# Rope tables beside the out panels of the first layer; heads, last head and VectorE's order at the ups rearranged

## The chip, the cores and the metric

One NeuronCore of a Trainium2 chip runs the whole kernel in one launch. The metric is the device time in microseconds (us); lower is better. Three runs of the kernel before took 1066.48, 1071.78 and 1073.33 us, median 1071.78. The profiled execution took 1071.31 us, with a span of 1069.6 us between its first and last record.

The engines are named PE (TensorE: matmuls; PEld are its weight loads), DVE (VectorE), ACT (ScalarE), POOL (GpSimd) and SP (it only issues the weight transfers). Each runs its own instructions in order and waits on semaphores.

## The reference, cut to what matters

256 tokens of 1024 features go through one layer of a first kind and two layers of a second kind, all in 32-bit floats.

```
# first block
u = rmsnorm(h); u_ssm, q, k, v = split(u @ w_in)
y_ssm  = s5_branch(u_ssm)             # 16 pairs of groups, complex scan over time, gelu, glu
y_attn = stick_breaking(q, k, v)      # 8 heads of 64
gates  = sigmoid(u @ w_gate + b_gate)
merged = g_ssm * (y_ssm @ w_up_ssm) + g_attn * (y_attn @ w_up_attn)
h = h + merged @ w_out
h = h + relu(rmsnorm(h) @ w_ff1)**2 @ w_ff2 ; h = rmsnorm(h)
# second block: ada = silu(c) @ w_ada + b_ada (shift, scale, gate of both layers)
# cos, sin = rope_tables(positions): angle = position * inv_freq, used by both layers
# each layer: wide projection, two convolution branches, attention with rope, merge, w_o, layer norm
```

The rope tables depend on the positions alone, so they may be made anywhere ahead of the second block. The ada vector depends on c alone, and its 24 panels are spread over the kernel.

## The kernel before, in words

Activations lie transposed, features on partitions and 256 tokens along the free axis. Weights come in panels of 128x2048 elements (1 MB). SP loads panel after panel into four raw slots (L743); a slot is free again when its panel has been split, or, for an ada panel, when PE has used it. Each float weight is split in two: ACT copies the raw panel to a rounded `w_hi` (`high_halves`, L924, 1.9 us), and DVE (`low_halves`, L1234, 2.3 us) or POOL (L814, 4.6 us) subtracts to get `w_lo`. There are three slots of each. PE then makes a group of outputs in three passes (`blocks`, L1791): w_hi with the high part of the activations, w_hi with their low part, w_lo with the high part. Groups alternate between two PSUM banks, so group g+2 starts only when DVE or ACT has taken group g out (`take`). A group of a 1024-row panel is 48 matmuls, 5.8 to 5.9 us.

One function, `schedule()`, writes a single list of steps; every engine walks through it and does its own part of each step. So the place of a step in the list sets the order on every engine at once.

**Heads.** For each of the eight stick-breaking heads m, PE does: `stick_fails(m)` (cumulative sums by triangular matrices, L1973 to L1975), `ada_turn`, `stick_scores(m+1)`, `s5_out(m-1)` (L1949), an ada panel (L1812), `bu(2m+2)` (input of a pair of state groups, L1928), a gate panel (L1791) and `stick_out(m-1)` (weights times values, L1992, L1993). In `stick_scores(m+1)` the two score matmuls and the two of `bu(2m+1)` are interleaved:

```
bu_part(2 * hd - 1, 0)
pe.matmul(p_z[:, 0:T], k1[rows, f, 0:P], q1[rows, f, :], ...)
bu_part(2 * hd - 1, 1).then_inc(*event("bu", 2 * hd - 1))
pe.matmul(p_z[:, T:T + P], k1[rows, f, P:T], q1[rows, f, P:T], ...)
```

The score matmuls use 64 rows of the array, those of bu 32, and the half of `stick_out` for one head fills 64 of 128 columns. DVE masks the scores, ACT takes abs, exp and ln, DVE does two `state` steps a head (about 5 us each) and the small steps of the head. POOL makes the tables of waves for `state` and, from the fourth gate panel on, the low halves.

**Ups.** After the heads, ctx (the output of the attention) is split, and up_attn runs in two panels of two groups. Beside it DVE and ACT do the gelu of y (`s5_y`, `s5_gelu`, `s5_gelu_sig`, `s5_gelu_end`), and then glu, two ada panels, two up_ssm panels and four out panels follow. In `panel` DVE first makes all low halves it may run ahead to (`next_splits`), and only then takes the groups of this panel. The sum `merged` is split in four pieces (`split_rows`), and the first out panel waits piece by piece for them.

**ff and rope.** Eight chunks of ff1 and ff2 panels follow, ff2 one chunk behind. After the ff2 panels of the second chunk, DVE clears pads of two convolution buffers, makes rope angles (nine small operations on 64 partitions), waits for three sines of ACT, ends the tables, and scales some columns (`modulate_columns`).

Of the kernel before, what the change touches and what calls it, by code (L numbers as in the profile page):

```python
# [20 lines left out]
P = 128  # L21
T = 256
# [72 lines left out]
def schedule():  # L95
# [86 lines left out]
    for m in range(HEADS):  # L182
# [66 lines left out]
    for n in range(4):  # L249
# [20 lines left out]
    for c in range(chunks + 1):  # L270
# [19 lines left out]
        if c == 2:  # L290
            step("rope_tables")
            step("modulate_columns", 0)
# [151 lines left out]
def build(nc, t, out, marks, dry):  # L444
# [3 lines left out]
    with ctx:  # L448
# [443 lines left out]
        def _(act):  # L892
# [245 lines left out]
            def stick_out(hd, _):  # L1138
                if hd % 2:
                    i = hd // 2  # L1140
                    act.wait_ge(sem("o_stick"), over("o_stick", hd))
                    fn(context1[:, i, :], p_o[:, T * (i % 2):T * (i % 2) + T], ACT.Copy).then_inc(*c.event("ctx", i))

            def rope_tables(_, __):
# [50 lines left out]
            def ln_affine(l, _):  # L1195
                if l < LAYERS - 1:
                    act.wait_ge(sem("u_rows"), over("u_rows", l + 1, 1))
                for j in range(KT):
# [3 lines left out]
                    elif j < ACT_TILES:  # L1202
# [8 lines left out]
                         rope_tables=rope_tables, prescale=prescale, latent_sums=latent_sums,  # L1211
# [7 lines left out]
        def _(dve):  # L1219
# [271 lines left out]
            def stick_weights(hd, _):  # L1491
                dve.wait_ge(sem("fails"), over("fails", hd))
                if hd >= 2:
                    dve.wait_ge(sem("o_stick"), over("o_stick", hd - 2))
# [23 lines left out]
            def panel(p, _):  # L1518
                q = PANELS[p]
                job, l, n, g = q["job"], q["layer"], q["n"], q["g"]  # L1520
                if job != "up_attn":
# [3 lines left out]
                if job in ("up_attn", "up_ssm"):  # L1525
                    for i in range(2):
# [68 lines left out]
            def rope_tables(_, __):  # L1595

                for pad in (apad[:, :, 0:CONV_A - 1], bpad[:, :, 0:CONV_B - 1]):
                    dve.wait_ge(*c.last)
                    dve.memset(pad, 0.0).then_inc(*c.step())
                rows = slice(NOPE, P)  # L1600
                dve.wait_ge(sem("pos_landed"), 3 * 16)
                copy(nmean[rows], pos[rows, :]).then_inc(*c.step())
                ts(nmean[rows], nmean[rows], freq[rows, 0:1], None, ALU.mult).then_inc(*c.step())
                turns(nmean[rows], sin_cos[rows], cos_sin[rows])
                ts(nmean[rows], sin_cos[rows], 0.5, None, ALU.mult).then_inc(*c.event("rope_angle"))
                dve.wait_ge(sem("rope_sines"), over("rope_sines"))
# [134 lines left out]
            def ln_affine(l, _):  # L1741
                if l == LAYERS - 1:
                    before = c.last
                    for j in range(ACT_TILES, KT):
# [7 lines left out]
                         ada_end=ada_end, glu_mul=glu_mul, gate_take=gate_take, modulate=modulate, rope_tables=rope_tables, u2_piece=u2_piece, modulate_columns=modulate_columns,  # L1752
# [8 lines left out]
        def _(pe):  # L1761
# [155 lines left out]
            def bu_ready(r):  # L1917
# [7 lines left out]

            def bu_part(r, comp):
                f, rows = r // FOUR, slice(32 * (r % FOUR), 32 * (r % FOUR) + 32)
                return pe.matmul((p_bu, p_s)[r % 2][:, T * comp:T * comp + T], bt[rows, comp, f, :], ussm[rows, f, :],  # L1928
                                 start=True, stop=True)

            def bu(r, _):
                bu_ready(r)
                bu_part(r, 0)
                bu_part(r, 1).then_inc(*event("bu", r))
# [17 lines left out]
            def stick_scores(hd, _):  # L1952
# [37 lines left out]
            def weighted_values(values, weights, hd):  # L1990
                rows, at = slice(64 * (hd % 2), 64 * (hd % 2) + 64), T * (hd // 2 % 2)
                pe.matmul(p_o[rows, at:at + T], values[:, 0, DH * hd:DH * hd + DH], weights[:, 0:T], start=True, stop=False)  # L1992
# [150 lines left out]
```

## Time and profile before

| | |
|---|---|
| median of three runs | 1071.78 us |
| profiled execution | 1071.31 us |
| its span | 1069.6 us |
| PE busy | 1020.7 us, 95% |
| DVE busy | 696.7 us, 65% |
| ACT busy | 545.7 us, 51% |
| POOL busy | 376.4 us, 35% |
| heads | about 75 to 195 us |
| up_attn, glu, up_ssm | 198 to 238.6 us |
| out panels | 238.7 to 267 us |
| ff panels | 269.7 to 463 us |

Times in the rows are from the start of the span. PE is busy nearly all the time, so what counts are its waits, the length of its work, and the stretches in which its clock is granted at half (the profile's PEclk below 1.00).

### The profile page before, as it was taken

The numbers are of one execution on the slowest core, as the hardware profiler recorded it, in microseconds if no ns is written. First come the engines' busy times: TensorE is split into PE (matmuls) and PEld (weight loads), VectorE is DVE, ScalarE is ACT, GpSimd is POOL, SyncE is SP. The second block draws the span as 40 slices with busy tenths as digits, with TensorE's granted clock in tenths as the row PEclk, the third lists the DMA queues.
The fourth block names the chain that finished last, engine by engine and source line by source line (L and its number), as shares of the span: only waits on it lengthen the run. The fifth ranks groups of instructions, "written<-read, shape, count | busy, mean of one in ns | idle before, by whom it ended". The sixth has DMA issues, their size and how long they took to land.

```text
span 1069.6 us, 19601 instructions
## 1 busy us (share of the span) xinstructions
PE 1020.7 (95%) x8132; PEld 960.3 (90%) x8132; DVE 696.7 (65%) x1052; ACT 545.7 (51%) x631; POOL 376.4 (35%) x159
## 2 busy tenths in 40 slices
PE   7998999889999999999999999999999999999996
PEld 6985777779899999989999999999789999999995
DVE  4958788773435322345977986856449789877563
ACT  5455554744544444446654744644366456446442
POOL 3079673003487888710056530000100456300000
PEclk8998999999999999999999999999899999999998
DMA  8642444664774656553744555554556444564601
GB/s 278 197 159 81 157 157 159 222 212 158 242 231 126 194 193 187 186 175 123 237 129 148 161 175 178 160 195 158 153 163 203 153 130 150 182 192 147 209 19 40
DMA packets 159496, 179.58 MB, mean 168 GB/s; under 512 B 5040, under 2 KB 141744, under 8 KB 159408
## 3 DMA queue, kind: packets, MB, share of 16 engines
q1 hardware_dynamic: 159024, 177.22, 52.0%
q8 instruction: 65, 1.06, 0.4%
q0 software_dynamic: 384, 1.10, 0.3%
q14 instruction: 23, 0.19, 0.1%
HBM read 177.26 MB, written 1.05 MB: 167 GB/s over the span
## 4 chain that ended last, share of the span: by engine, by line
PE 76%; DVE 9%; issue 7%; ACT 5%; DMA 2%; POOL 1%; SPq 0%; DVEq 0%; ACTq 0%; POOLq 0%
PE pg L1791 64%; DVE p_bu L1669 2%; ACT w_hi L924 2%; PE p_s L1874 2%; DVE area L1243 2%; PE p_y L1949 1%; ACT u_hi L899 1%; PE pg L1812 1%; PE p_s L1767 1%; DVE area L1261 1%; PE p_s L1928 1%; DVE rows L1285 1%; DVE area L1247 1%; DMA area<-in_c_state 1%; PE p_bu L1928 1%
## 5 line engine op out<-in xcount | busy, mean ns | idle before, releaser
L814 POOL TENSOR_TENSOR w_lo<-raw,w_hi 128x2048 fp32r<-128x2048 f32 x61 | 285.3, 4688 | 316.9 <-ACT w_hi L924 316.9
L924 ACT ACTIVATE w_hi<-raw 128x2048 fp32r<-128x2048 f32 (+3 forms) x153 | 275.1, 1804 | 67.5 <-PE pg L1791 29.3
L1234 DVE TENSOR_TENSOR w_lo<-raw,w_hi 128x2048 fp32r<-128x2048 f32 (+2 forms) x92 | 190.7, 2084 | 61.0 <-ACT w_hi L924 60.8
L1791 PE MATMUL pg<-u_hi,w_hi 128*128 128x256 f32 x1536 | 213.5, 291 | 16.7 <-ACT u_hi L899 11.0
L1791 PEld LDWEIGHTS pg<-u_hi,w_hi 128*128 128x128 f32 x1536 | 195.9, 193 | 27.2 <-issue 11.4
L1791 PE MATMUL pg<-u_lo,w_hi 128*128 128x256 f32 x1536 | 202.9, 285 | 0.0
L1791 PE MATMUL pg<-u_hi,w_lo 128*128 128x256 f32 x1536 | 200.2, 283 | 0.0
L1791 PEld LDWEIGHTS pg<-u_lo,w_hi 128*128 128x128 f32 x1536 | 194.3, 195 | 0.0
L1791 PEld LDWEIGHTS pg<-u_hi,w_lo 128*128 128x128 f32 x1536 | 191.4, 192 | 0.0
L930 ACT ACTIVATE area<-pg 128x512 f32<-128x512 f32 (+1 forms) x92 | 54.1, 588 | 155.5 <-PE pg L1791 143.6
L1669 DVE SCALAR_TENSOR_TENSOR p_bu<-area,par,p_bu 128x256 f32<-128x256 f32 x232 | 93.9, 483 | 0.8
L1261 DVE TENSOR_TENSOR h<-pg,h 128x512 f32<-128x512 f32 x36 | 24.9, 692 | 60.0 <-PE pg L1791 59.0
L1243 DVE TENSOR_TENSOR area<-area 128x512 f32<-128x512 f32 (+5 forms) x67 | 44.2, 660 | 27.0 <-ACT area L930 24.4
L878 POOL TENSOR_SCALAR area<-h,scale,shift 128x256 f32<-128x256 f32 x8 | 8.1, 1019 | 143.1 <-DVE h L1312 143.1
L899 ACT ACTIVATE area<-area 128x512 f32<-128x512 f32 (+7 forms) x53 | 31.7, 598 | 51.7 <-DVE area L1545 47.4
L1791 PE MATMUL pg<-vb_hi,w_hi 128*128 128x256 f32 x320 | 45.8, 285 | 5.1 <-DVE area L1261 3.1
L1791 PE MATMUL pg<-va_hi,w_hi 128*128 128x256 f32 x288 | 41.9, 286 | 5.3 <-ACT w_hi L924 2.4
L1791 PEld LDWEIGHTS pg<-vb_hi,w_hi 128*128 128x128 f32 x320 | 41.3, 191 | 6.3 <-DVE area L1261 3.5
L1791 PE MATMUL pg<-vb_lo,w_hi 128*128 128x256 f32 x320 | 45.2, 283 | 0.0
L1791 PE MATMUL pg<-vb_hi,w_lo 128*128 128x256 f32 x320 | 45.2, 283 | 0.0
L1791 PEld LDWEIGHTS pg<-va_hi,w_hi 128*128 128x128 f32 x288 | 37.5, 192 | 6.6 <-issue 3.0
L1285 DVE RECIPROCAL rows<-root 128x256 f32<-128x256 f32 x11 | 19.3, 1753 | 36.5 <-ACT root L899 36.2
(221 smaller groups left out, 1343.6 us busy)
## 6 DMA issues: line engine op xcount, KB each, us to landing
raw<-in_w_in SPq DMA_DIRECT2D x68, 1024.0 KB, 5.4
raw<-in_w_ff SPq DMA_DIRECT2D x32, 1024.0 KB, 5.6
raw<-in_w_ada SPq DMA_DIRECT2D x24, 1024.0 KB, 5.3
raw<-in_w_gate SPq DMA_DIRECT2D x8, 1024.0 KB, 7.8
raw<-in_w_o SPq DMA_DIRECT2D x8, 1024.0 KB, 5.2
raw<-in_w_out SPq DMA_DIRECT2D x4, 1024.0 KB, 8.7
raw<-in_w_b_out SPq DMA_DIRECT2D x4, 1024.0 KB, 5.1
raw<-in_w_c_out SPq DMA_DIRECT2D x4, 1024.0 KB, 5.5
```

The costliest lines, as they stand in the source:

```text
L814: pool.tensor_tensor(w_lo[:, s, 0:n], raw[:, r, 0:n], w_hi[:, s, 0:n].bitcast(F32), ALU.subtract).then_inc(sem(f"raw_free{r}"), 1)
L899: return act.activation(out_, in_, func, **kw)
L924: act.activation(dst, src, ACT.Copy).then_inc(*(c.event("w_hi", q["s"]) if i == len(parts) - 1 else c.step()))
L930: act.activation(dst, src, func, **kw).then_inc(*c.bank_free(g))
L1234: ins = dve.tensor_tensor(dst, src, hi.bitcast(F32), ALU.subtract)
L1243: return dve.tensor_tensor(out_, a, b, op)
L1261: dve.tensor_tensor(out_, a, b, op).then_inc(*c.bank_free(g))
L1285: dve.reciprocal(rstd[:, which, :], root[:, which, :]).then_inc(*c.event("rstd", key))
L1669: ins = dve.scalar_tensor_tensor(out=dst, in0=apad[:, j, k:k + T], scalar=w, in1=partial[j], op0=ALU.mult, op1=ALU.add)
L1791: ins = pe.matmul(pg[g % 2][0:m, i * T:i * T + T], w[:, k, a:a + m], x[:, k, :], start=x is x_hi and w is wh and (i, k) == turns[0], stop= ...
L1874: ins = pe.matmul(p_s[:, region * T:region * T + T], ones[:, :], src[:, i, :], start=i == 0, stop=i == KT - 1)
L1928: return pe.matmul((p_bu, p_s)[r % 2][:, T * comp:T * comp + T], bt[rows, comp, f, :], ussm[rows, f, :], start=True, stop=True)
```

## The change

1. `stick_out` handles two heads at once: after `s5_out` of heads 2, 4 and 6 for the pair before, and once after the loop for heads 6 and 7. Its four matmuls alternate between the two column halves, as the context step of the second block does. The wait of DVE's `stick_weights` now names the pair.
2. The matmuls of `bu(2m+1)` are no longer interleaved with the scores; they follow both of them.
3. At the last head, ACT makes the high halves of the second up_attn panel (`high_ahead`) right after the split of ctx, ahead of the gelu's square.
4. In the up_ssm panels DVE makes only the low halves of the panel itself ahead of the takes; those of further panels come after the take and the sum of the first group of the first panel.
5. The rope tables are made at the out panels: angles after out 0, sines after out 1, the end and `modulate_columns(0)` after out 2. Only the clearing of the pads stays in the ff part. The angles also wait for the last `cx`, since their rows are shared with states of the heads.

```diff
-        else:
-            step("bu", 2 * m + 1)
+        step("bu", 2 * m + 1)
         if m:
             step("s5_out", m - 1)
...
+        if m and m % 2 == 0:
+            step("stick_out", m - 2)
         ada_panel(m + 1)
...
-        if m:
-            step("stick_out", m - 1)
-    step("stick_out", HEADS - 1)
+    step("stick_out", HEADS - 2)
     step("ada_turn", 10)
     step("s5_out", HEADS - 1)
     step("split", "ctx")
+    step("high_ahead", count["split"] + 2)
     step("s5_y", WT - 1)
     step("s5_gelu")
     step("table_set", "sigmoid_and_others")
-    step("high_ahead", count["split"] + 2)
     step("s5_gelu_sig")
...
+        if n == 0:
+            step("rope_angles")
         if n == 1:
             step("ada_end", 0)
+            step("rope_half")
+        if n == 2:
+            step("rope_tables")
+            step("modulate_columns", 0)
...
         if c == 2:
-            step("rope_tables")
-            step("modulate_columns", 0)
+            step("pads")
...
# VectorE, panel
-                if job != "up_attn":
+                if job == "up_ssm":
+                    low_halves(first_splits(q["s"] + 1, ahead))
+                elif job != "up_attn":
                     low_halves(next_splits(p, ahead))
...
                             tt(merged[:, a:a + 2, :], merged[:, a:a + 2, :], tmp[:, 0:2, :],
                                ALU.add).then_inc(*c.event("rows", "u1", a // 2))
+                            if n == 0 and i == 0:
+                                low_halves(next_splits(p, ahead))
...
# TensorE, stick_scores
-                if hd:
-                    bu_ready(2 * hd - 1)
-                    bu_part(2 * hd - 1, 0)
                 pe.matmul(p_z[:, 0:T], k1[rows, f, 0:P], q1[rows, f, :], start=True, stop=True)
-                if hd:
-                    bu_part(2 * hd - 1, 1).then_inc(*event("bu", 2 * hd - 1))
                 pe.matmul(p_z[:, T:T + P], k1[rows, f, P:T], q1[rows, f, P:T], start=True, stop=True).then_inc(*event("z", hd))
...
# TensorE, stick_out
-                pe.wait_ge(sem("w_stick"), over("w_stick", hd))
+                pe.wait_ge(sem("w_stick"), over("w_stick", hd + 1))
...
-                weighted_values(v1, stick_w[:, hd % 2], hd).then_inc(*event("o_stick", hd))
+                weighted_pair(v1, stick_w, hd).then_inc(*event("o_stick", hd // 2))
```

## Rows read from the trace of the kernel before

**Rows 1.** First part of the page: busy time, share, instructions
```profile
PE 1020.7 (95%) x8132; PEld 960.3 (90%) x8132; DVE 696.7 (65%) x1052; ACT 545.7 (51%) x631; POOL 376.4 (35%) x159
```

**Rows 2.** Stretches: length, busy PE PEld DVE ACT POOL, PEclk, DMA share, GB/s
```profile
131.20:145.40 14.20, 14.20 (x109) 10.83 (x110) 11.73 (x19) 8.66 (x12) 9.87 (x6) 1.00 0.46 149
145.40:161.30 15.90, 15.90 (x109) 11.40 (x110) 12.20 (x20) 8.10 (x13) 14.33 (x10) 0.89 0.41 132
206.40:211.00 4.60, 4.55 (x25) 4.58 (x26) 4.49 (x4) 1.18 (x2) 0.00 (x0) 0.63 0.73 232
247.40:270.00 22.60, 22.60 (x186) 21.25 (x183) 5.68 (x8) 11.79 (x13) 9.20 (x2) 1.00 0.59 186
340.00:352.00 12.00, 10.05 (x83) 9.78 (x82) 8.64 (x10) 8.69 (x8) 11.29 (x3) 1.00 0.27 90
```

**Rows 3.** Timeline, one head on PE: start, length, engine, line, tiles, count
```profile
156.75 0.65 PE L1992 MATMUL p_o<-area 128*64 128x256 f32 x2
157.55 0.70 PE L1973 MATMUL p_c<-area,ntri 128*128 128x256 f32 x2
...
158.96 0.69 PE L1928 MATMUL p_s<-area 32*128 32x256 f32 x2
...
161.25 0.63 PE L1949 MATMUL p_y<-area 128*32 128x256 f32 x4
```

**Rows 4.** Timeline of PE at head 0, where scores stand alone
```profile
70.67 1.13 PE L1928 MATMUL p_bu<-area 32*128 32x256 f32 x4 [0.32 <-ACT area L899]
71.73 0.70 PE L1963 MATMUL p_z<-area 64*128 64x256 f32 x2
...
72.58 1.21 PE L1791 MATMUL pg<-u_hi,w_hi 128*128 128x256 f32 x8
```

**Rows 5.** Timeline of PE, a pair of heads in the second block
```profile
574.46 0.65 PE L1982 MATMUL p_o<-area 128*64 128x256 f32 x4
...
575.26 0.55 PE L2032 MATMUL p_c<-ident,area 128*128 128x128 f32 x3
```

**Rows 6.** Timeline of DVE: masking of scores, in brackets its idle time before
```profile
131.26 0.56 DVE L1243 TENSOR_TENSOR area<-p_z,neg 128x384 f32<-128x384 f32 x1 [0.53 <-PE p_z L1966]
```

**Rows 7.** Timeline of PE: its wait at head 1
```profile
94.23 0.83 PE L1973 MATMUL p_c<-area,ntri 128*128 128x256 f32 x2 [2.25 <-DVE area L1251]
```

**Rows 8.** Landing of the second up_attn panel, whose transfer is issued at 191.3
```profile
DMA to landing us min/median/max: 5.2/5.2/5.2
```

**Rows 9.** Timeline at up_attn
```profile
199.10 1.06 ACT L899 ACTIVATE area<-area 128x1024 f32<-128x1024 f32 x1 [1.97 <-DVE area L1251]
...
201.47 1.91 ACT L924 ACTIVATE w_hi<-raw 128x2048 fp32r<-128x2048 f32 x1
...
203.41 2.29 DVE L1234 TENSOR_TENSOR w_lo<-raw,w_hi 128x2048 fp32r<-128x2048 f32 x1 [2.00 <-ACT w_hi L924]
...
205.62 1.48 DVE L1261 TENSOR_TENSOR area<-pg,area 128x512 f32<-128x512 f32 x2
...
206.45 1.35 PE L1791 MATMUL pg<-va_hi,w_hi 128*128 128x256 f32 x8 [2.44 <-ACT w_hi L924]
207.20 1.23 DVE L1243 TENSOR_TENSOR area<-area 128x1024 f32<-128x1024 f32 x1
```

**Rows 10.** Timeline at up_ssm and the first out panel
```profile
230.24 0.68 DVE L1261 TENSOR_TENSOR area<-pg,area 128x512 f32<-128x512 f32 x1
...
231.07 1.19 PE L1791 MATMUL pg<-va_hi,w_hi 128*128 128x256 f32 x8 [1.53 <-DVE area L1261]
...
241.53 0.74 PE L1791 MATMUL pg<-u_hi,w_hi 128*128 128x256 f32 x4 [0.78 <-ACT u_hi L899]
```

**Rows 11.** Timeline at the rope tables in the ff part
```profile
333.67 0.63 DVE L1255 CAST rows<-pos 64x256 f32<-64x256 int32 x1
...
340.72 0.69 DVE L1545 SCALAR_TENSOR_TENSOR area<-pg,rows 128x512 f32<-128x512 f32 x1
...
351.83 1.19 PE L1791 MATMUL pg<-vb_hi,w_hi 128*128 128x256 f32 x8 [1.95 <-issue]
```

More of the change, by code:

```diff
@@ L1138, in stick_out, with rope_half @@
             def stick_out(hd, _):
[L1139 to L1144, printed above, removed]
+                i = hd // 2
+                act.wait_ge(sem("o_stick"), over("o_stick", i))
+                fn(context1[:, i, :], p_o[:, T * (i % 2):T * (i % 2) + T], ACT.Copy).then_inc(*c.event("ctx", i))
+            def rope_half(_, __):
                 act.wait_ge(sem("rope_angle"), over("rope_angle"))
@@ L1493, in stick_weights @@
                 if hd >= 2:
-                    dve.wait_ge(sem("o_stick"), over("o_stick", hd - 2))
+                    dve.wait_ge(sem("o_stick"), over("o_stick", (hd - 2) // 2))
                 tt(stick_w[:, hd % 2], p_c[:, 0:384], stick_z[hd % 2], ALU.add).then_inc(*c.event("logw", hd))
@@ L1593, in gate_take, with pads @@
                     take(g, bconv[:, 2 * n:2 * n + 2, :], both, bconv[:, 2 * n:2 * n + 2, :], ALU.mult)
-            def rope_tables(_, __):
+            def pads(_, __):
                 for pad in (apad[:, :, 0:CONV_A - 1], bpad[:, :, 0:CONV_B - 1]):
@@ L1599, in rope_tables, with rope_angles @@
                     dve.memset(pad, 0.0).then_inc(*c.step())
+            def rope_angles(_, __):
                 rows = slice(NOPE, P)
                 dve.wait_ge(sem("pos_landed"), 3 * 16)
+                dve.wait_ge(sem("cx"), over("cx", HEADS - 1))
                 copy(nmean[rows], pos[rows, :]).then_inc(*c.step())
@@ L1605, in rope_tables @@
                 ts(nmean[rows], sin_cos[rows], 0.5, None, ALU.mult).then_inc(*c.event("rope_angle"))
+            def rope_tables(_, __):
+                rows = slice(NOPE, P)
                 dve.wait_ge(sem("rope_sines"), over("rope_sines"))
@@ L1751, in _ @@
                          stick_scores=stick_scores, stick_soft=stick_soft, stick_weights=stick_weights,
-                         ada_end=ada_end, glu_mul=glu_mul, gate_take=gate_take, modulate=modulate, rope_tables=rope_tables, u2_piece=u2_piece, modulate_columns=modulate_columns,
+                         ada_end=ada_end, glu_mul=glu_mul, gate_take=gate_take, modulate=modulate, pads=pads, rope_angles=rope_angles, rope_tables=rope_tables, u2_piece=u2_piece, modulate_columns=modulate_columns,
                          latent_norm=latent_norm, rope_k=rope_k, rope_q=rope_q, conv_a=conv_a, conv_b=conv_b, scores=scores,
@@ L1915, in s5_turn, with bu @@
                 ins.then_inc(*event("bt_ps"))
-            def bu_ready(r):
+            def bu(r, _):
                 pe.wait_ge(sem("bt"), over("bt", 1))
@@ L1924, in bu_ready @@
                     pe.wait_ge(sem("root"), over("root", ("norm", 0)))
-            def bu_part(r, comp):
                 f, rows = r // FOUR, slice(32 * (r % FOUR), 32 * (r % FOUR) + 32)
[L1928 to L1934, printed above, removed]
+                bank_ = (p_bu, p_s)[r % 2]
+                for comp in range(2):
+                    ins = pe.matmul(bank_[:, T * comp:T * comp + T], bt[rows, comp, f, :], ussm[rows, f, :],
+                                    start=True, stop=True)
+                ins.then_inc(*event("bu", r))
             def s5_out(j, _):
@@ L1988, in weighted_pair @@
                 return ins
-            def weighted_values(values, weights, hd):
-                rows, at = slice(64 * (hd % 2), 64 * (hd % 2) + 64), T * (hd // 2 % 2)
-                pe.matmul(p_o[rows, at:at + T], values[:, 0, DH * hd:DH * hd + DH], weights[:, 0:T], start=True, stop=False)
-                return pe.matmul(p_o[rows, at + P:at + T], values[:, 1, DH * hd:DH * hd + DH], weights[:, T:T + P],
-                                 start=False, stop=True)
             def stick_out(hd, _):
-                pe.wait_ge(sem("w_stick"), over("w_stick", hd))
+                pe.wait_ge(sem("w_stick"), over("w_stick", hd + 1))
                 for s, v in emptied(groups_of("v")):
                     pe.wait_ge(s, v)
-                if hd >= 2:
+                if hd:
                     pe.wait_ge(sem("ctx"), over("ctx", hd // 2 - 1))
-                weighted_values(v1, stick_w[:, hd % 2], hd).then_inc(*event("o_stick", hd))
+                weighted_pair(v1, stick_w, hd).then_inc(*event("o_stick", hd // 2))
             def latent_stats(l, _):
```

2 lines of the change are left out of this document (1 added, 1 removed).

## The prediction

> **What bounds the kernel now.** I read the busy shares first. PE is busy for 1020.7 of 1069.6 us [rows 1], so the change can gain in three ways only: by less PE work, by fewer waits of PE, or by a shorter time at half clock. The busy times by stretch come next. A head takes PE 14.20 us without a gap while DVE works 11.73 us; one head took 15.90 us with the same 109 matmuls, at a mean clock of 0.89, that is with part of it at 1.2 GHz instead of 2.4, which cost 1.70 us [rows 2]. In the heads PE's own work is thus the bound. Then I read the timeline around each changed step. At the ups and at the rope tables PE does wait, and there the question is which instruction comes last.
>
> **Heads, stick_out in pairs.** One head's stick_out fills PE from 156.75 to 157.55, 0.80 us [rows 3]. The second block makes a pair in the form that the change takes over, from 574.46 to 575.26, also 0.80 us [rows 5]: the second head costs nothing. Heads 0 to 5 were six such pieces and become three; heads 6 and 7 already followed one another. Gain 3 x 0.80 = 2.4 us. The pair now stands after s5_out and waits for the weights of its second head. ACT makes these while PE is at the scores, so I cost the wait at nothing; uncovered, it would be under 1 us a pair. ACT's copy of ctx moves with it, ahead of ada_take, which waits for a later group anyway.
>
> **Heads, bu behind the scores.** The interleaved form runs from 158.96 to 161.25, 2.29 us [rows 3]. Apart, bu takes 70.67 to 71.73, 1.06 us, and the scores 71.73 to 72.58, 0.85 us, each with the step over to what follows [rows 4]. So 2.29 - 1.91 = 0.38 us a head. The same trace gives this row for and row against, but a rule pulls the other way: the two kinds of matmul lie in different row groups, and the Trainium skill's TensorEngine Tiling (Array Packing), Key Properties, says that different tiles can execute in parallel, by which the interleaved form should cost no more than its longer half. The same list says that changing the tiling mode drains the engine. By the first rule alone the step would lose overlap, about 1 us a head; rows 3 against 4 side with the second.
>
> Of seven heads, the first gives nothing: behind it PE waits 2.25 us for DVE [rows 7], and comes to that wait earlier. Six heads give 6 x 0.38 = 2.3 us. PE's head goes from 14.20 to about 13.4 us. DVE's own cycle: in the tightest head it sat idle 0.53 us ahead of the masking [rows 6], and the scores now reach it before bu, 1.2 us sooner. With 11.73 to 12.20 us busy [rows 2] it still fits, with little to spare. Late next, if it doesn't, is the softplus that stick_fails waits for. **Heads: 4.7 us.** Bounds: 2.4 (the pairs alone) and 6.4 (the 1.70 us at half clock goes too).
>
> **up_attn.** Now ACT squares at 199.10, changes its table, copies w_hi of the second panel at 201.47, DVE makes w_lo at 203.41 and takes the groups only at 205.62; PE waits 2.44 us to 206.45 [rows 9]. The row names w_hi, but the bank that DVE's first take frees (0.69 us into that pair) falls in the same tenth. The panel had landed at 191.3 + 5.2 = 196.5 [rows 8], and ACT was idle for 1.97 us before the square [rows 9], a hole as long as the 1.91 us copy. So the copy moves into the hole and the square stays where it is. DVE then makes w_lo right after its inner part of the gelu (an operation on 1024 columns, 1.23 us), about 201.45 to 203.75, takes at 203.8, and PE begins at 204.6: 1.85 us gained.
>
> Behind that wait came the stretch at a clock of 0.63, 4.6 us long [rows 2]: 0.37 x 2 x 4.6 = 3.4 us at 1.2 GHz, which cost 1.7 us. A wait of 0.6 us should not bring it; waits of 1.53 and 1.95 us [rows 10, 11] did not. The Trainium skill, TensorE: Matmul & The Clock Gate, section HAM oscillation, says as much of waits, that an idle gap between bursts can throttle the engine again; rows 2 has a drop with no gap before it too, so waits are not the whole cause. By the rule the whole 1.7 us is gained; by a drop that comes anyway, none. I take it. But PE then outruns DVE: after two takes (to 205.2), gelu's end (1.23), w_lo of glu (2.29) and the low half of y (1.23) [rows 9], with gaps, DVE frees the bank for glu at about 210.9, against PE's 210.4. Of 3.55 us 2.8 remain. **up_attn: 2.8 us**, bounds 1.0 (the clock drops anyway) and 3.5.
>
> **up_ssm.** Before, two low halves (2.29 us each [rows 9]) stood ahead of the first take at 230.24, and PE waited 1.53 us [rows 10]. After, the take and the sum come at about 226.6 to 228.0, then the two low halves to 232.6, then the second take. PE starts the second panel at 231.07 - 1.53 = 229.5 without a wait; its third pass needs its w_lo at 231.4, ready at 230.4. Its second group waits for the second take, to about 233.4: 1.2 us. So the wait is largely moved, only 0.3 us smaller. The gain is later: the sums and splits of the pieces for out 0 follow without the 2.29 us low half that the second panel had ahead of its takes. The last high piece comes at 239.1; the pass that took up at 241.53 after a 0.78 us wait [rows 10] can take up at 239.2. That is 2.3 us. The low half put off (out 1), and that of out 2, then stand ahead of the take of out 0: about 0.2 us lost. **up_ssm: 2.1 us**, bounds 0 and 2.8. Raw slots come free up to 2.3 us later here, but transfers queue behind one another in that stretch, so they should land as before.
>
> **Rope.** The angles began at 333.67, and DVE's next take came at 340.72, with PE's group ready about 338.0; the delay passed down two ff panels until PE waited 1.95 us to 351.83 [rows 11], all that PE idles in its 12 us stretch (10.05 busy) [rows 2]. Gone: **1.95 us**; bounds 1.0 (the slow low halves of that stretch keep a part) and 2.0. In the new place DVE is busy 5.68 of 22.6 us and ACT 11.79 [rows 2]: the 7 us between 333.67 and 340.72 [rows 11], sines of ACT included, are spread over three out panels of 5.9 us. Covered by them, they cost nothing; without that cover the sines would hold the squares of norm 1 up by 1 to 2 us. The pads (0.3 us) stay.
>
> **Sum.** 4.7 + 2.8 + 2.1 + 1.95 = 11.5 us. The profiled execution took 1071.3 us (span 1069.6 and 1.7 around it), 0.5 us below the median of 1071.8. 1071.3 - 11.5 = 1059.8, **1060 us**.
>
> **Rivals.** (1) *The ups pay little.* DVE is the engine with the longest queue between 198 and 245, and my gains there come from places in it: if w_lo or a take comes 2 to 3 us later than I place it, the ups give 1 of 4.9. For it: PE's waits move rather than vanish in up_ssm. Against: ACT's hole. 1071.3 - 7.6 = 1063.7.
> (2) *DVE becomes the bound of the heads.* For it: 0.53 us of idle time in the tightest head [rows 6]; against: 1.5 us of softer arrival and only 12.2 busy. Heads give 1 instead of 4.7: 1063.5.
> (3) *Slower: long stretches at half clock in the heads.* The shorter head moves small matmuls together (s5_out, stick_out, ada, bu) between the full panels. A drop already came with no gap before it (1.70 us) [rows 2]. Short drops in all six heads would cost 10 us and only cancel the gain; if each of the six cost 3 us, 18 - 11.5 = 6.5 us remain, 1078. It decides from 2 us a head. Against it: the stretch of small matmuls gets shorter, by 0.38 and 0.80 us.
> (4) *Step 4 of the change does nothing*, since w_hi of out 0 comes too late for the put-off halves: that is rival 1 in part, 1062.
>
> **Chances.** Forecast 0.66, with a range of its own of 1057 to 1063 (clock luck of 1.7 us both ways and the bounds). Rivals 1 and 4 together 0.17, rival 2 0.10, rival 3 0.04, several small losses together 0.03. 1 per cent is 10.7 us, about what a measurement of this kernel tells from no change, and 1061 us is where faster begins: three quarters of the forecast case lie below, nothing of the rivals. So faster 0.5, slower by over 1% 0.03, within it 0.47. Range 1056 to 1067: the lower end takes the best bounds (6.4 + 3.5 + 2.8 + 2.0 = 14.7), the upper end leaves only 4 us, the worst bounds (2.4 + 1.0 + 0 + 1.0).
>
> **What would show it.** Heads: 13.4 us from s5_out to s5_out, seven fewer switches of kind, stick_out pairs of 0.8 us. If PE waits for DVE at L1973, rival 2. up_attn: ACT's w_hi ends by the square, PE's wait is under 1 us, and clock 1.00 from 204 to 211 (less the shift of the heads). up_ssm: the wait stands before the second group of the second panel. ff: no wait of PE where 1.95 us was. Wrong would make me: new clock drops, a late landing at out, or a wait in the norm after out.

## The result, and the profile after

The changed kernel took 1053.93, 1054.17, 1055.18 and 1058.53 us, median 1054.68, against 1071.70 for the kernel before in the same comparison. The ratio is 0.9859, with a 95% interval of 0.9823 to 0.9894: faster by 1.1 to 1.8%. The profiled execution is the slowest of the four (1058.53 us, span 1056.7 us), 12.9 us of span under that of before. So two things have to be explained: the 12.9 us between the two traces, and the 4 us by which the other three executions of the changed kernel beat its own profiled one.

First the page: busy times, then the chain. To compare with [rows 1].

```profile
PE 1011.7 (96%) x8132; PEld 957.7 (91%) x8132; DVE 696.7 (66%) x1052; ACT 545.7 (52%) x631; POOL 375.9 (36%) x159
```

PE issues the same 8132 matmuls and is busy 9.0 us less, partly by less waiting between small matmuls and partly by less time at half clock; the other 3.9 us are waits. Busy times of stretches, to compare with [rows 2] (length, PE, PEld, DVE, ACT, POOL, PEclk, DMA share, GB/s):

```profile
114.20:128.00 13.80, 13.80 (x112) 10.86 (x111) 11.47 (x19) 8.59 (x13) 9.35 (x6) 1.00 0.50 154
128.00:140.80 12.80, 12.80 (x103) 10.44 (x103) 11.34 (x20) 8.16 (x12) 12.19 (x9) 1.00 0.52 164
...
198.00:211.00 13.00, 12.42 (x103) 11.87 (x105) 9.34 (x8) 4.67 (x6) 0.00 (x0) 1.00 0.51 168
...
328.00:341.00 13.00, 13.00 (x111) 13.00 (x110) 4.67 (x6) 7.61 (x7) 8.80 (x3) 1.00 0.52 184
```

Heads last 13.8 and 12.8 us in turn, where they lasted 14.2; the clock is 1.00 in the middle heads and at up_attn; and the ff part has no wait. One head of the timeline on PE, to compare with [rows 3]:

```profile
167.37 0.70 PE L1967 MATMUL p_z<-area 64*128 64x256 f32 x2
...
168.21 1.12 PE L1940 MATMUL p_s<-area 32*128 32x256 f32 x4
169.27 0.63 PE L1957 MATMUL p_y<-area 128*32 128x256 f32 x4
...
171.12 0.65 PE L1984 MATMUL p_o<-area 128*64 128x256 f32 x4
...
171.92 0.85 PE L1824 MATMUL pg<-raw,silu_c 128*32 128x256 f32 x12
```

Scores and bu take 167.37 to 169.27, 1.90 us, and the pair 0.80 us, both as read from [rows 4] and [rows 5]. At up_attn, to compare with [rows 9], ACT first, then DVE, then PE:

```profile
191.32 1.91 ACT L928 ACTIVATE w_hi<-raw 128x2048 fp32r<-128x2048 f32 x1
193.38 1.06 ACT L903 ACTIVATE area<-area 128x1024 f32<-128x1024 f32 x1 [0.15 <-DVE area L1254]
```
```profile
195.62 2.28 DVE L1237 TENSOR_TENSOR w_lo<-raw,w_hi 128x2048 fp32r<-128x2048 f32 x1
197.82 1.48 DVE L1264 TENSOR_TENSOR area<-pg,area 128x512 f32<-128x512 f32 x2
```
```profile
198.65 1.18 PE L1803 MATMUL pg<-va_hi,w_hi 128*128 128x256 f32 x8 [0.34 <-ACT w_hi L928]
...
204.87 1.18 PE L1803 MATMUL pg<-vb_hi,w_hi 128*128 128x256 f32 x8 [0.24 <-issue]
```

The copy fills the hole ahead of the square, and PE's wait fell from 2.44 to 0.34 us. At up_ssm and the first out panel, to compare with [rows 10]:

```profile
224.33 1.22 PE L1803 MATMUL pg<-va_hi,w_hi 128*128 128x256 f32 x8 [0.76 <-DVE area L1264]
...
230.35 0.74 PE L1803 MATMUL pg<-u_hi,w_hi 128*128 128x256 f32 x4 [0.78 <-ACT u_hi L903]
```

The wait now stands ahead of the second group of the second up_ssm panel. Last, the new place of the rope steps: DVE, POOL and PE of the changed kernel.

```profile
249.46 0.69 DVE L1264 TENSOR_TENSOR h<-pg,h 128x512 f32<-128x512 f32 x1 [5.88 <-PE pg L1803]
250.26 1.33 DVE L1254 SCALAR_TENSOR_TENSOR rows<-rows 64x256 f32<-64x256 f32 x1
...
252.27 0.17 DVE L1250 TENSOR_SCALAR scale<-ada 128x8 f32<-128x8 f32 x1
...
252.88 4.45 DVE L1250 TENSOR_SCALAR rest_g<-par 128x8 f32<-128x8 f32 x1
257.44 0.69 DVE L1264 TENSOR_TENSOR h<-pg,h 128x512 f32<-128x512 f32 x1
```
```profile
246.69 4.61 POOL L818 TENSOR_TENSOR w_lo<-raw,w_hi 128x2048 fp32r<-128x2048 f32 x1 [78.23 <-ACT w_hi L928]
252.70 4.61 POOL L818 TENSOR_TENSOR w_lo<-raw,w_hi 128x2048 fp32r<-128x2048 f32 x1 [1.39 <-ACT w_hi L928]
```
```profile
258.85 1.13 PE L1886 MATMUL p_s<-area,ones 128*128 128x256 f32 x4 [0.95 <-ACT area L903]
```

The same operation on 8 columns lasts 0.17 us at 252.27 and 4.45 us at 252.88, until POOL's low half ends at 257.31. DVE takes out 3 only then, the last squares of norm 1 are late, and PE waits 0.95 us, where it had not waited before. POOL's first low half, 246.69 to 251.30, holds an operation of the tables too: the one at 250.26 lasts 1.33 us and ends at 251.59, where the same operation lasts 0.42 us in a kernel that makes it with POOL idle (the early tables, below). The take at 249.46, which reads a PSUM bank, keeps its 0.69 us in the middle of that same low half.

**Where 12.9 us went**, by landmarks on PE in the two traces (us from one landmark to the next):

| stretch | before | after | gain | forecast |
|---|---|---|---|---|
| start to the scores of head 0 | 71.73 | 72.51 | -0.8 | 0 |
| scores of head 0 to up_attn | 126.27 | 119.78 | 6.5 | 4.7 |
| up_attn to glu | 15.77 | 12.58 | 3.2 | 2.8 |
| glu to up_ssm | 9.54 | 9.59 | 0 | 0 |
| up_ssm to the ada panel behind out 0 | 23.06 | 20.74 | 2.3 | 2.3 |
| from there to the ada panel behind out 3 | 21.47 | 21.63 | -0.2 | -0.2 |
| from there to the ada panel behind the first ff panel | 9.34 | 10.29 | -0.9 | 0 |
| from there to the first sums of norm 2 | 178.45 | 175.89 | 2.6 | 1.95 |
| the rest of PE's work | 604.18 | 603.94 | 0.2 | 0 |

The rows add up to 12.9 us. The first one is scatter: up to the scores of head 0 both kernels do the same, and over all 14 profiled executions these begin anywhere between 71.5 and 72.7 us. Of the 6.5 us of the second row, 5.7 lie between heads 2 and 7 and 1.2 ahead of head 2, and 0.4 are lost behind head 7.

### The profile page after: what moved, and what is told of

It is laid out like the page before. It is cut to its first block, busy times and chain, and to the rows that moved or that the text cites. A ratio compares the mean times of both kernels' runs of the same rounds, so it can differ in the third digit from the quotient of the medians.

```text
span 1056.7 us, 19594 instructions
## 1 busy us (share of the span) xinstructions
PE 1011.7 (96%) x8132; PEld 957.7 (91%) x8132; DVE 696.7 (66%) x1052; ACT 545.7 (52%) x631; POOL 375.9 (36%) x159
## 3 DMA queue, kind: packets, MB, share of 16 engines
q8 instruction: 65, 1.06, 0.4%
## 4 chain that ended last, share of the span: by engine, by line
PE 75%; DVE 11%; issue 7%; ACT 5%; DMA 1%; POOL 1%; SPq 0%; DVEq 0%; ACTq 0%; POOLq 0%
PE pg L1803 65%; DVE p_bu L1681 2%; PE p_s L1886 2%; DVE area L1246 2%; PE p_y L1957 1%; ACT w_hi L928 1%; ACT u_hi L903 1%; PE pg L1824 1%; PE p_s L1779 1%; DVE area L1264 1%; DVE rows L1288 1%; DVE area L1250 1%; PE p_s L1940 1%; DMA area<-in_c_state 1%; PE p_bu L1940 1%
## 5 line engine op out<-in xcount | busy, mean ns | idle before, releaser
L1803 PE MATMUL pg<-u_hi,w_hi 128*128 128x256 f32 x1536 | 213.7, 291 | 15.5 <-ACT u_hi L903 11.3
L1552 DVE SCALAR_TENSOR_TENSOR area<-pg,rows 128x512 f32<-128x512 f32 x16 | 11.1, 692 | 54.7 <-PE pg L1803 54.2
```

Of the source, the lines that this page charges most:

```text
L1803: ins = pe.matmul(pg[g % 2][0:m, i * T:i * T + T], w[:, k, a:a + m], x[:, k, :], start=x is x_hi and w is wh and (i, k) == turns[0], stop= ...
```

## The experiments

Each was timed in several rounds beside the kernel before on the same chip. The kernels of the first five were built from the kernel before, with one part of the change each. Each kernel has one profiled execution (the changed kernel and the form with early tables have two), so what a trace shows of half clock is shown for that execution only.

**Pairs alone** (stick_out of the change, bu still interleaved).

```diff
+        if m and m % 2 == 0:
+            step("stick_out", m - 2)
         ada_panel(m + 1)
...
-        if m:
-            step("stick_out", m - 1)
-    step("stick_out", HEADS - 1)
+    step("stick_out", HEADS - 2)
```

> The kernel before with stick_out in pairs alone. My theory: three of the six separate pieces of 0.80 us go, PE from the head-0 scores to the first up_attn matmul is 2.4 us shorter, so about 1069 us. Rival (the stretch at half clock in the heads depends on how small matmuls are grouped, not on their number): the mean clock in the heads changes too, and the time moves by a further 1.7 us either way. Rival (DVE bounds the heads): PE waits at L1973 and nothing is gained.

Measured: 1067.35 us against 1069.23, ratio 0.9989 (0.9969 to 1.0010), which doesn't tell it from no change. The trace is sharper. Starts of `stick_fails` in three heads in a row:

```profile
124.00 0.59 PE L1972 MATMUL p_c<-area,ntri 128*128 128x256 f32 x2
...
137.22 0.59 PE L1972 MATMUL p_c<-area,ntri 128*128 128x256 f32 x2
...
151.38 0.59 PE L1972 MATMUL p_c<-area,ntri 128*128 128x256 f32 x2
```

Heads of 13.22 and 14.16 us in turn, where the kernel before has 14.21: 1.03 us a pair, a little over my 0.80. From the `stick_fails` of head 2 to that of head 7 the five heads last 68.94 us, before 72.72. Of these 3.78 us only 2.1 are the pairs; the other 1.7 are the head at half clock, which is gone. From the `stick_fails` of head 7 to up_attn it takes 12.46 us, before 12.04, so the three pairs are worth 3 x 1.03 - 0.42 = 2.7 us. That and the 1.7 us make 4.4, more than the 1.2 us that the ratio gives and the 3.3 us that its interval allows. The profiled execution shows one reason: it has a stretch at half clock in another place, at the first out panel, which the kernel before hasn't there.

```profile
232.80:239.60 6.80, 6.28 (x30) 5.98 (x29) 4.18 (x4) 2.43 (x2) 0.00 (x0) 0.50 0.00 0
```

From up_ssm to the ada panel behind out 0 it takes 25.82 us, before 23.06. Whether other executions of this kernel have it is not known.

**bu apart alone.**

```diff
-                if hd:
-                    bu_ready(2 * hd - 1)
-                    bu_part(2 * hd - 1, 0)
                 pe.matmul(p_z[:, 0:T], k1[rows, f, 0:P], q1[rows, f, :], start=True, stop=True)
-                if hd:
-                    bu_part(2 * hd - 1, 1).then_inc(*event("bu", 2 * hd - 1))
```

> The kernel before with bu placed behind both score matmuls alone. My theory: 0.38 us in each of six heads, 2.3 us together, about 1069 us; the block of scores and bu takes 1.91 us instead of 2.29. Rival (matmuls in different row groups overlap when interleaved): the block gets longer by up to 1 us a head, and the kernel slower by up to 6 us. Clock theory: if the drop at 145 us goes here too, 1.7 us more.

Measured: 1063.85 us against 1069.23, ratio 0.9948 (0.9922 to 0.9973), the largest gain of a single part.

```profile
122.67 0.70 PE L1966 MATMUL p_c<-area,ntri 128*128 128x256 f32 x2
...
136.49 0.70 PE L1966 MATMUL p_c<-area,ntri 128*128 128x256 f32 x2
...
150.31 0.70 PE L1966 MATMUL p_c<-area,ntri 128*128 128x256 f32 x2
```

Heads of 13.82 us: 0.39 us saved, as worked out. The rival, overlap between row groups, is refuted. The traces show where the 0.39 us lie. The interleaved block of the kernel before begins with bu at 158.96 and ends at 161.25 [rows 3]; between them:

```profile
159.59 0.70 PE L1963 MATMUL p_z<-area 64*128 64x256 f32 x2
160.21 0.69 PE L1928 MATMUL p_s<-area 32*128 32x256 f32 x2
160.84 0.49 PE L1966 MATMUL p_z<-area 64*128 64x128 f32 x2
```

The two pieces of bu take 0.63 us each from start to start, 1.26 together; in the changed kernel, at 168.21, the same matmuls in one piece take 1.06. The scores take 0.62 and 0.41 us, and 0.84 together from 167.37 to 168.21. The matmuls are the same; each of the two kinds stands in two pieces instead of one, and each cut costs 0.2 us. And here too no head of the profiled execution stands at half clock. By time the part is worth 5.6 us (2.9 to 8.3), by its terms in the trace 6 x 0.39 + 1.7 = 4.0.

**The high half ahead of the square, alone.**

```diff
     step("split", "ctx")
+    step("high_ahead", count["split"] + 2)
     step("s5_y", WT - 1)
     step("s5_gelu")
     step("table_set", "sigmoid_and_others")
-    step("high_ahead", count["split"] + 2)
```

> The kernel before with the high half of the second up_attn panel ahead of the gelu's square alone. My theory: PE's wait ahead of the second up_attn panel falls from 2.44 to about 0.5 us and the half clock behind it goes; glu starts 2.8 us sooner, about 1069 us. Rival (the clock drops anyway): PE's wait falls but the 1.7 us stay, and glu starts about 1 us sooner. Rival (the copy delays the square, for the panel lands late): no gain.

Measured: 1064.95 us against 1069.23, ratio 0.9961 (0.9935 to 0.9988). The wait ahead of the second panel:

```profile
199.76 1.18 PE L1791 MATMUL pg<-va_hi,w_hi 128*128 128x256 f32 x8 [0.34 <-ACT w_hi L924]
```

From up_attn to glu 12.57 us instead of 15.77: the whole 3.2 us of the changed kernel. But the share that I gave to the clock was wrong in kind. The next experiment, which doesn't touch up_attn, keeps the 2.43 us wait:

```profile
202.93 1.18 PE L1795 MATMUL pg<-va_hi,w_hi 128*128 128x256 f32 x8 [2.43 <-ACT w_hi L924]
```

and has no half clock behind it; its stretch lasts 14.66 us, as does that of the pairs alone. So of the five profiled executions with that wait (before, pairs, bu apart, DVE's order, rope) three have the half clock behind it and two don't, and it costs 15.77 - 14.66 = 1.1 us, not 1.7, which fits a PE that at half speed waits less for DVE afterwards (argued, not tested). The wait's own part is 2.1 us.

**DVE's order at up_ssm, alone.**

```diff
-                if job != "up_attn":
+                if job == "up_ssm":
+                    low_halves(first_splits(q["s"] + 1, ahead))
+                elif job != "up_attn":
                     low_halves(next_splits(p, ahead))
...
+                            if n == 0 and i == 0:
+                                low_halves(next_splits(p, ahead))
```

> The kernel before with VectorE's new order at the up_ssm panels alone. My theory: from the start of up_ssm to the start of the second out panel PE takes 2.1 us less, about 1069.7 us; PE waits no more ahead of the second up_ssm panel and about 0.8 to 1.2 us ahead of its second group. Rival (the waits only move): under 0.5 us gained.

Measured: 1067.96 us against 1069.23, ratio 0.9977 (0.9955 to 1.0000). From up_ssm to the ada panel behind out 0 it takes 20.73 us, to that behind out 3 21.62, in all 2.2 us less than before. The waits did move, and the gain comes from behind them, as forecast: a wait of the kernel before ahead of the first out panel,

```profile
238.66 1.19 PE L1791 MATMUL pg<-u_hi,w_hi 128*128 128x256 f32 x8 [1.61 <-issue]
```

is gone here and in the changed kernel.

**The rope tables alone.**

```diff
+        if n == 0:
+            step("rope_angles")
         if n == 1:
             step("ada_end", 0)
+            step("rope_half")
+        if n == 2:
+            step("rope_tables")
+            step("modulate_columns", 0)
...
         if c == 2:
-            step("rope_tables")
-            step("modulate_columns", 0)
+            step("pads")
```

> The kernel before with the move of the rope tables alone. Theory: the 1.95 us wait in the ff part goes, but 0.9 us come back ahead of norm 1, where DVE's last small operation (rest_g) is held by POOL's low half for over 4 us and the take of out 3 is late: net gain 1.0 to 1.6 us. Rival (the 0.9 us of the changed kernel come from the other steps): net gain 2 to 2.5 us and no wait of PE for the squares ahead of ff.

Measured: 1068.86 us against 1070.04, ratio 0.9984 (0.9967 to 1.0000). The ff part gains 2.4 us (176.05 us to the sums of norm 2, before 178.45), and 1.04 us come back ahead of it (10.38 us between the two ada panels, before 9.34), by the same rows as in the changed kernel:

```profile
264.77 4.45 DVE L1252 TENSOR_SCALAR rest_g<-par 128x8 f32<-128x8 f32 x1
```

Net 1.4 us. So the loss belongs to the rope move, not to the other parts.

The five ratios multiply to 0.9860, and the changed kernel has 0.9859 and, again, 0.9855: together the parts account for the whole, though each ratio alone is uncertain by 2 to 3 us.

**The end of the tables behind out 1.** The changed kernel with

```diff
             step("rope_half")
-        if n == 2:
             step("rope_tables")
             step("modulate_columns", 0)
```

> The changed kernel with the end of the rope tables and the scaled columns moved from behind out 2 to behind out 1, where POOL has not begun. Theory: rest_g takes 0.17 us again, PE's wait of 0.95 us for the last squares falls to about 0.1 to 0.5, and the kernel gains 0.9 us against the changed one. Rival (the take of out 3 is late for another reason): no difference.

Measured: 1052.42 us (5 runs) here and 1056.6 (6 runs) in a later comparison, all 11 runs between 1051.64 and 1058.03, median 1055.16; the changed kernel's 10 runs have a median of 1054.05. By time nothing can be told. By the trace the mechanism is shown (POOL's first low half comes later than these operations): the operation takes 0.17 us, and PE doesn't wait for the last squares.

```profile
241.12 0.17 DVE L1249 TENSOR_SCALAR rest_g<-par 128x8 f32<-128x8 f32 x1
```
```profile
253.61 1.13 PE L1885 MATMUL p_s<-area,ones 128*128 128x256 f32 x4
```

The stretch of 10.29 us is back at 9.34.

**The changed kernel again.**

> The changed kernel itself, as the yardstick of this call. Expected from its earlier runs: 1054 to 1058 us; theory on the spread: runs differ by how long PE stays at half clock, so the time goes with the mean clock at about 10.6 us a hundredth or 1058.5 at 0.984 and 1054 at 0.987. Rival: the spread has nothing to do with the clock.

Measured: 1053.31 us, six runs from 1052.61 to 1058.49, ratio 0.9855 (0.9832 to 0.9878). Its profiled execution has a span of 1051.2 us, 5.5 us under that of the first, with the same instructions. Stretches of the first and of this execution:

```profile
80.00:95.00 15.00, 11.43 (x86) 9.57 (x86) 14.00 (x21) 8.74 (x11) 14.11 (x12) 1.00 0.46 141
95.00:106.00 11.00, 10.99 (x51) 6.69 (x51) 10.20 (x17) 5.82 (x8) 10.37 (x10) 0.53 0.00 0
```
```profile
80.00:95.00 15.00, 13.13 (x90) 11.27 (x89) 14.01 (x22) 8.70 (x11) 14.11 (x12) 0.89 0.45 141
95.00:106.00 11.00, 11.00 (x90) 8.69 (x89) 10.21 (x17) 6.61 (x9) 10.45 (x9) 1.00 0.44 138
```

In the one PE is at half clock for some 10 us from 95 on, in the other for some 3.4 us from 86 on. The `stick_fails` of heads 1 and 2 on PE, in the one and in the other:

```profile
95.01 0.94 PE L1975 MATMUL p_c<-area,ntri 128*128 128x256 f32 x2 [2.25 <-DVE area L1254]
...
112.83 0.59 PE L1975 MATMUL p_c<-area,ntri 128*128 128x256 f32 x2
```
```profile
94.03 0.70 PE L1975 MATMUL p_c<-area,ntri 128*128 128x256 f32 x2 [0.76 <-DVE area L1254]
...
106.98 0.59 PE L1975 MATMUL p_c<-area,ntri 128*128 128x256 f32 x2
```

Between them pass 17.82 us in the one, 12.95 in the other: this one stretch is 4.9 of the 5.5 us by which the two spans differ. Over the whole span the two have nearly as much half clock, some 33 and 30 us by their mean clocks, so it is where the half clock falls, with the waits around it, that differs, and not much how long it is in all. From the `stick_fails` of head 0 to that of head 2 the changed kernel makes a long form, 32.61 us (the early tables had 32.58 once), and a short one, 27.73 (the early tables had exactly that too). The kernel before has both as well, without the pair and the spread bu: 33.80 us in its profiled execution and with rope alone, 28.99 with the high half ahead alone. These are not the only two: the stretch lasts 28.61 us with bu apart alone, 29.46 with the pairs alone and 30.32 with DVE's order alone. The long form goes with one order of events, in all four executions that have it (before, rope alone, the changed kernel, the early tables once): PE waits 2.25 us at head 1, and 10.2 us of half clock begin within a microsecond of that wait's end. In nine executions the half clock begins earlier, between 82.1 and 87.8 us, and PE waits 0.8 us at head 1 or not at all; in the last one, that with the idle matmuls below, the wait is 1.36. The theory on the spread holds in so far as the two profiled executions differ mostly in a stretch with half clock, but the mean clock of a run is a poor sign of it: over the six runs the fit is 4.5 us a hundredth, not 10.6, and a run at 0.984 took 1053.62 us where one at 0.989 took 1055.78.

**DVE's order at heads 0 and 1.** The changed kernel with the low half of gate 1 behind the masking, state 1 behind the softplus, and one table load:

```diff
             step("stick_scores", m + 1)
+        if m == 0:
+            step("gate_low", len(panels) + 1)
...
         step("stick_soft", m)
+        if m == 1:
+            step("state", 1)
...
-                if hd == 0:
+                if hd < 2:
                     act.preload_act_table_set("natural_log_exp_and_others")
```

> The changed kernel with DVE's order at the first two heads changed: the low half of the gate panel behind the masking of head 1, the second state step behind the softplus of head 1, and one table load for exp and ln instead of two. PE should no longer wait 2.25 us at the cumulative sums of head 1. Theory (the half clock from 95 to 105 us follows from that wait): it goes as well, worth 5 us, together 7 us. Rival (it comes from the small matmuls of that head, as the one at 145 us in the kernel before did): only the wait of 2.25 us is gained, and the half clock stays 7 to 10 us long.

Measured: 1055.10 us (4 runs, 1055.00 to 1056.27), ratio to before 0.9862. The wait at head 1 went as planned: from the `stick_fails` of head 1 to that of head 2 12.83 us. The half clock stayed, 10 us long, and only came sooner:

```profile
83.00:94.00 11.00, 11.00 (x50) 7.81 (x49) 10.35 (x15) 4.05 (x6) 10.35 (x8) 0.53 0.49 159
```

So my theory that it follows from that wait fell: it begins at 83 us, before the place where the wait had been. Nor is it shown that the new order took the wait away, or brought the half clock sooner: with DVE's old order, the pairs alone and DVE's order alone at up_ssm have half clock from 82.6 and 82.1 us, 10.2 us long too, and no wait at head 1. But it costs little there, in a head in which PE waits for DVE at full clock too: from head 0 to head 2 pass 28.71 us, 1.0 more than in the short form and 3.9 less than in the long one. The same order on top of the early tables:

> The yardstick with DVE's new order at the first two heads. Its first trial removed the wait of PE at head 1 and yet was not faster, since in the profiled run the half clock lasted 10 us. Theory (net of the clock it gains the wait of 0.8 to 2.3 us, and the clock there varies from run to run): 0 to 2 us faster. Rival (the shift of work makes the long form of the half clock regular): 1 to 3 us slower, with a mean clock 0.002 to 0.003 lower in all runs.

Measured: 1053.41 us (4 runs, 1052.98 to 1054.60), ratio 0.9854 (0.9830 to 0.9879). From head 0 to head 2 it takes 28.74 us. Its four runs lie within 1.6 us, those of the order without the early tables within 1.3, where the changed kernel's and the early tables' series spread over 5 to 6. So the order may take out the long form at the price of the short one; with four runs and one profiled execution each, and early half clock with the old order too, that is a guess, and the medians don't separate.

**Idle matmuls in heads 0 and 1**, in the form with early tables.

```diff
+        if m < 2:
+            step("keep_heads", 4)
         step("stick_fails", m)
...
+        if m == 0:
+            step("keep_heads", 4)
         if 2 * m + 2 < PAIRS:
             step("bu", 2 * m + 2)
...
+            def keep_heads(n, _):
+                for _ in range(n):
+                    pe.matmul(p_o[:, 0:P], ones[:, :], ones[:, :], start=True, stop=True)
```

> The yardstick with four idle matmuls of 128x128 on an unused bank ahead of each of three waits of PE in heads 0 and 1 (they compute nothing of the output). Theory (the half clock at 83 to 105 us follows from PE doing little there): it becomes shorter or goes, 1 to 5 us faster, heads' clock at 0.99 or more. Rival (0.9 us of matmuls at three waits don't change it): the same time, or up to 1.5 us slower where they outlast the waits.

Measured: 1052.95 us (4 runs, 1052.40 to 1055.81), ratio 0.9854 (0.9828 to 0.9879). Three of the four runs have a mean clock of 0.990, which none of 21 runs of the changed kernel and its early-tables form reached (0.983 to 0.989). Its profiled execution, though, is the fourth:

```profile
80.00:95.00 15.00, 13.63 (x103) 11.65 (x104) 14.05 (x21) 8.71 (x12) 14.11 (x12) 1.00 0.44 141
95.00:106.00 11.00, 11.00 (x62) 6.71 (x61) 10.28 (x17) 7.19 (x9) 10.37 (x10) 0.69 0.03 8
```

The half clock is milder there (0.69 where the first has 0.53) and not gone; from head 0 to head 2 pass 31.01 us, between the two forms. The time is no lower than the best runs of the others. Suggestive, not shown.

**bu interleaved again**, in the form with early tables, whose second series is the yardstick.

```diff
-        step("bu", 2 * m + 1)
+        if m + 1 == HEADS:
+            step("bu", 2 * m + 1)
...
+                if hd:
+                    r = 2 * hd - 1
+                    bu_ready(r)
+                    bu_part(r, 0)
                 pe.matmul(p_z[:, 0:T], k1[rows, f, 0:P], q1[rows, f, :], start=True, stop=True)
+                if hd:
+                    bu_part(r, 1).then_inc(*event("bu", r))
```

> The changed kernel with the end of the rope tables behind out 1, once more, as the yardstick of this call: 1052.4 us expected from its earlier runs, 1052 to 1054 by every theory.

> The yardstick with the interleaved form of scores and bu back. Theory (switches between kinds of matmul cost time): 2.3 us slower. Second theory, from the profiles so far (with the interleaved form four of five had a stretch at half clock in the middle of the heads or just behind, without it none of five): such a stretch comes back, 1.7 us more, so 4 us slower in all, about 1056.5. Rival (the stretch comes by chance, whatever the form): no stretch more often than not, 2.3 us slower.

Measured: 1055.59 us (6 runs, 1054.12 to 1058.51) against 1056.6 of the yardstick (6 runs, 1052.50 to 1057.44): by time no difference. The yardstick's profiled execution, 1057.25 us, has the long form at heads 0 and 1 (32.58 us against 28.18 here), which more than outweighs the 2.3 us of interleaving; whether its other executions have it is not known. By the trace the five middle heads last 68.94 us, against 67.01: 1.93 us, or 0.386 us a head, the cost of interleaving once more. No stretch at half clock came back in the five middle heads or at up_attn. So my second theory, that interleaving alone brings it, is refuted for a kernel with the pairs.

## Why the prediction was right, point by point

The direction was right, and the size was too small. I said 1060 us, in a range of 1056 to 1067. The measured ratio, on the 1071.78 us that I started from, gives 1056.7, just inside the range (1052.8 to 1060.4 by its interval); the median itself, 1054.7, lies 1.3 us under the lower end, for which I had added up all the best bounds. So the range held by a narrow margin, and only by the ratio. The clock in the heads, which I had left out of the sum, is the largest of what was missing; the rest is in the last point below. By the terms:

**Pairs**, forecast 0.80 us each, are worth 1.03 in the heads, since the step on its own also had its entry and exit; 0.42 us come back behind head 7, so 2.7 us for my 2.4.

**bu apart**, forecast 0.38 us a head: 0.39 measured, and 0.386 in the reverse. The row decided rightly against the rule: the Trainium skill, TensorEngine Tiling (Array Packing), Key Properties, says that different tiles can run in parallel and that a change of tiling mode drains the engine. By these rows the second governs: with the entry and the exit counted, five changes of kind cost 0.39 us more than three, 0.2 us a change, and interleaving won nothing by overlap. That the change of mode is what costs the 0.2 us is the page's account; the rows show only that each further change of kind has that price.

**The clock in the heads** is the term that I mis-sized. I took "heads: 4.7 us" with the 1.7 us of the head at half clock only as a bound. That head stands in all four profiled executions with the heads of before, at another head each time (15.9 us once, 14.2 otherwise), and in none of the ten with pairs, with bu apart, or with both. So it is a part of the gain in these executions, 1.7 us: 5.7 us over the five middle heads, 72.72 to 67.01. The runs' mean clocks lean the same way, 0.986 over the ten runs of the changed kernel and 0.981 over 59 of the kernel before. For the pairs alone the times don't confirm it, and there the half clock stood at the first out panel instead. Which of the two edits is needed: either. What brings it stays open; shown is only that a head shortened by either edit didn't have it.

**VectorE as the bound of the heads** (rival 2) is refuted: no middle head of any kernel waits for DVE. **Long half clocks in the heads** (rival 3): a long one exists, at heads 0 and 1, but the kernel before has it too, and it adds spread rather than a loss.

**up_attn**, 2.8 forecast and 3.2 measured, came out nearly right by two wrong parts: 2.1 us from the wait where I had 1.85 less 0.75, and 1.1 from the clock where I had 1.7. That "a wait of 2.44 us brings half clock" holds in three of five executions. Nor did shorter waits rule it out, as I took it: the 6.8 us of the pairs alone came behind a wait of 2.07 us. And 3.2 us is the larger of two values: in the second profiled execution of the changed kernel, PE waits 0.79 us instead of 0.34, and up_attn to glu takes 13.30 us. From DVE's operation on `va_lo` to PE's second panel pass 7.11 us in the one and 7.12 in the other (9.20 before): there DVE and ACT set the pace, and a PE that comes sooner only waits longer.

**up_ssm**, 2.1 forecast: 2.2 measured, with the wait moved where I put it (0.76 us for my 1.2).

**Rope** is where a step failed: "covered by them, they cost nothing". I counted only DVE's idle time in the new place, 5.68 of 22.6 us busy, and not that POOL begins its low halves there, at 246.7 and 252.7; the same row has POOL busy for 9.20 us [rows 2]. The cost is 0.95 us. That is the rule of the Trainium skill, SBUF — State Buffer, in its section on SBUF's two separate sides: the port pair that VectorE and GpSimd share is an exclusive lock, held for the whole instruction, so the loser blocks fully. The rows agree: 0.17 us becomes 4.45, ending with POOL's instruction. The trace of the kernel before had it already, in the ff part, where POOL works on w_lo from 287.27 us on and an operation that takes 0.69 us elsewhere lasts 3.77:

```profile
288.67 3.77 DVE L1243 TENSOR_TENSOR vb_lo<-area,vb_hi 128x512 fp32r<-128x512 f32 x1 [3.75 <-ACT vb_hi L899]
```

Not every DVE operation is held: the take from PSUM at 249.46 is not. In the old place the gain was 2.4 to 2.6 us for my 1.95.

**The median against the sum.** The terms give 12.9 us between the two profiled executions, which both have the long form at heads 0 and 1. Over all runs, the median is 1069.54 us for 59 runs of the kernel before (beside the experiments) and 1054.05 for 10 of the changed one, 15.5 apart. The profiled execution of before lies 1.8 us over its median (1071.31), that of the changed kernel 4.5 over its own, and the difference of the two is the 2.7 us between sum and medians. The rest of the 17 us of the first comparison is the scatter of the kernel before, whose median there was 1071.70. Whether the changed kernel falls into the long form more seldom, and why, is open: its ten runs are too few, and only profiled executions show the form.

No version here is shown to be faster than the changed kernel. The early tables take away a wait of 0.95 us that both traces show, which 5 us between executions hide.

## What to carry to other kernels

Where PE has no gap, count the changes of array mode between its small matmuls: grouping the same kind, and pairing heads on the two column halves, was worth 0.4 us a head and 1 us a pair. A cover for a moved VectorE step must be free of GpSimd work as well as of VectorE's own, even though a take from PSUM was not held here; put even operations of 0.2 us ahead of it. And one profiled execution can't size a stretch at half clock: take a second of the same kernel before you give it a price.

## What was not expected of the hardware

The granted clock fell to half at heads 0 and 1 in all 14 profiled executions, for 3.4 to 10.2 us, starting anywhere between 82 and 96 us. One kernel gave a head of 17.82 us in one execution and of 12.95 in the next. Half clock did not begin behind two of five waits of 2.4 us at up_attn. And its price is not set by its length: against the short form, which has 3.4 us of it, 10.2 us cost 4.9 us more with the waits around them when they began at 95 us, and 1.0 us more when they began at 83 us, where PE waits for DVE at full clock too.
